# Attention scores from split halves: three fp32r passes in place of fp32 matmuls, in a hybrid decoder block on one core

## The chip, the cores and the metric

The kernel runs on one core of a Trainium2 chip. A core has a matrix engine (TensorE, PE in the profile; PEld is its loading of weights), a vector engine (VectorE, DVE), a scalar engine (ScalarE, ACT), GpSimd (POOL), and a sync engine (SP) which issues most of the transfers here. PE writes only to PSUM, eight banks of 128 partitions by 512 fp32 values; ACT and DVE read PSUM and move results to SBUF. The engines run side by side and wait for each other at semaphores. The metric is the device time of one execution in microseconds, as the median of the runs shown.

## What is computed

A decoder block over 512 tokens of width 1024: an attention branch and a diagonal state-space branch from one projection, gated and mixed, then an MLP with squared ReLU. The change touches the attention branch, which takes the difference of two softmax maps per head:

```python
# N_HEADS 8, HEAD_DIM 64, V_DIM 128, two maps m per head, Q_BLOCK 128
s = jnp.einsum('bhmqd,bhmkd->bhmqk', q_blk, k).astype(jnp.float32) * scale
s = s + bias[None, :, None]
s = jnp.where((rel >= 0)[None, None, None], s, -jnp.inf)
p = jax.nn.softmax(s, axis=-1)
w = p[:, :, 0] - lam * p[:, :, 1]
return jnp.einsum('bhqk,bhkv->bhqv', w.astype(v.dtype), v)
```

Everything is fp32 at the interface.

## The kernel before

One hand-written program for each engine. Large matrix products run as three passes in fp32r: both operands are split into a high half, rounded to fp32r, and a low half, the remainder, and `mm3` adds high x high, high x low and low x high (lines 1621 to 1623). Weights come in units of 128 x 1024 values through a ring of four buffers: SP loads `raw`, ACT writes `w_hi` (line 605), DVE writes `w_lo` by a subtraction (line 985), PE uses both.

The attention stage walks 32 blocks n, four blocks i of 128 queries for each head h. A block attends to the 128 (i + 1) keys at or before it, so its widths are 128, 256, 384 and 512. The order in a block is written out by hand, each engine for itself:

- PE, `scores(n)` (line 1888): for each of the two maps one fp32 matmul with a contraction of 64 rows, map 0 from partitions 0 to 63 of `qT` and `kT`, map 1 from 64 to 127, into PSUM banks 0 and 1. Behind it in the same block comes half of a projection of q or k for the next head (`qk_part`, 12 matmuls of `mm3`, bank 4), then the transposes of the finished weights of the block before (`turn_w`, line 1897), and in blocks 1 to 16 a readout of the state-space branch (lines 1822, 1825). The value matmuls of two blocks before (`pv`, line 1907) stand ahead of or behind the scores or behind the projection, depending on i.
- DVE, `pre(n)` (line 1274): adds the bias and takes the maximum out of PSUM; `post(n)` (lines 1284 to 1289) combines the two maps. In the second block of a head it also gates the output of the head before (`gate_o`, line 1297).
- ACT: the exponentials (line 718), `w_hi`, the copy of the transposed weights (`copy_wT`, line 727), and in the second and the fourth block of a head the copy of the finished q or k from PSUM (`copy_qk`, line 711).

The next head's q is projected in blocks 0 and 1 of a head and copied in block 1, its k in blocks 2 and 3 and copied in block 3. PE's next use of bank 4 waits for that copy, and the first scores of a head wait for the copy of its k. Before the loop the first head's q and k are projected (units U_QK and U_QK + 1) and copied in the same way; DVE finishes the `w_lo` subtractions up to unit U_QK + 3 and the gates (line 1257) and then enters the loop.

Of the kernel before, what the change touches and what calls it, by code (L numbers as in the profile page):

```python
# [25 lines left out]
F32 = mybir.dt.float32  # L26
F32R = mybir.dt.float32r

P = 128
SEQ, D_MODEL = 512, 1024  # L30
N_HEADS, HEAD_DIM, V_DIM = 8, 64, 128
# [7 lines left out]
TOK = SEQ // P  # L39
# [27 lines left out]
B_SCORE, B_WT, B_O, B_QK, B_Y, B_S, B_T = 0, 2, 3, 4, 5, 4, 4  # L67
# [13 lines left out]
def build(nc, x, g_mix, w_in, lambda_q1, lambda_k1, lambda_q2, lambda_k2, subln_g, rel_bias,  # L81
# [4 lines left out]
    at = {"next": base}  # L86

    def sb(name, shape, dt=F32, offset=None):

        size = 4 * int(np.prod(shape[1:]))  # L90
        if offset is None:
            offset = at["next"]
            at["next"] += (size + 31) // 32 * 32
        at[name] = offset
        return nc.alloc_sbuf_tensor_at(name, list(shape), dt, offset=offset)

    def sem(name):
        return ctx.enter_context(nc.semaphore(name))
# [13 lines left out]
    UTc = sb("UTc", [P, PAIRS, P])  # L112
    CL = sb("CL", [P, 2, PAIRS, CHUNK + 1, SSM_GROUP])
    S = sb("S", [P, 2, PAIRS, CHUNKS])
    qT = sb("qT", [P, 2, SEQ])
    kT = sb("kT", [P, 2, SEQ])
    bias = sb("bias", [P, 2, SEQ])
    Pm = sb("Pm", [P, 2, 2, SEQ])
    wT = sb("wT", [P, 2, SEQ])
# [47 lines left out]
    taps = sb("taps", [P, UT, TAPS * SSM_GROUP], offset=at["S"])  # L167
    toep = sb("toep", [P, SSM_GROUPS, P], offset=at["BT"])

    u_pairs = sb("u_pairs", [P, PAIRS, CHUNK, SSM_GROUP], offset=at["u_sb"])  # L170
    y_rows = sb("y_rows", [P, TOK, PAIRS, 2, SSM_GROUP], offset=at["u_sb"])
    em = sb("em", [P, 2, PAIRS, CHUNKS // 2], offset=pt + 16384)
# [26 lines left out]
    ps = ctx.enter_context(nc.psum_tensor("ps", [P, 8, 512], F32))  # L199
# [40 lines left out]
    y_turned = sem("y_turned"); gelu_done = sem("gelu_done")  # L240
    gT_hi_done = sem("gT_hi_done"); gT_lo_done = sem("gT_lo_done")

    qk_copied = sem("qk_copied")
    score_ready = sem("score_ready"); score_read = sem("score_read"); nmax_ready = sem("nmax_ready")
    exp_done = sem("exp_done"); att_step = sem("att_step"); wT_ready = sem("wT_ready")
    wT_copied = sem("wT_copied"); pv_done = sem("pv_done"); o_squared = sem("o_squared")
# [102 lines left out]
    def qk_bank(v):  # L349

        return B_SCORE if v == 1 else B_QK
# [585 lines left out]
    def _(dve):  # L937
# [10 lines left out]
        TT, TS, STT = nc.vector.tensor_tensor, nc.vector.tensor_scalar, nc.vector.scalar_tensor_tensor  # L948
# [58 lines left out]
        for j in range(2):  # L1007
# [22 lines left out]
            op1=ALU.max).then_inc(args_ready, 1)  # L1030
# [72 lines left out]
        for n in (1, 2, 4):  # L1103
            q = [powers[:, n, ri, :].unsqueeze(1).to_broadcast([P, n, PAIRS]) for ri in range(2)]
# [26 lines left out]
        for ri in range(2):  # L1131
            for g2 in range(2):
                rows, cols = slice(64 * g2, 64 * g2 + 64), slice(16 * g2, 16 * g2 + 16)
# [22 lines left out]
            op0=ALU.mult, op1=ALU.subtract).then_inc(CL_done, 2)  # L1156
# [54 lines left out]
        for b in range(UT):  # L1211
            at0 = taps[:, b, own:own + SSM_GROUP]
            STT(out=at0, in0=eye16[:, :], scalar=d_col[:, b:b + 1], in1=at0, op0=ALU.mult,
                op1=ALU.add).then_inc(taps_set, 1)
# [51 lines left out]
        def pre(n):  # L1266
# [11 lines left out]
            dve.wait_ge(score_read, 2 * n + 2)  # L1278
            TS(nmx[:, n % 2, :], mx[:, n % 2, :], -1.0, None, ALU.mult).then_inc(nmax_ready, 1)  # L1279

        def post(n):
            L = P * (n % TOK + 1)
            dve.wait_ge(exp_done, 2 * n + 2)
            nc.vector.reciprocal(rinv[:, n % 8, :], sums[:, n % 2, :]).then_inc(att_step, 1)
            dve.wait_ge(att_step, 3 * n + 1)
            STT(out=cfac[:, n % 2, :], in0=rinv[:, n % 8, 1:2], scalar=sums[:, n % 2, 0:1], in1=nlam[:, 0:1],
                op0=ALU.mult, op1=ALU.mult).then_inc(att_step, 1)
            dve.wait_ge(att_step, 3 * n + 2)
            STT(out=Pm[:, n % 2, 0, 0:L], in0=Pm[:, n % 2, 1, 0:L], scalar=cfac[:, n % 2, :],
                in1=Pm[:, n % 2, 0, 0:L], op0=ALU.mult, op1=ALU.add).then_inc(att_step, 1)  # L1290

        def gate_o(h):
            dve.wait_ge(o_squared, TOK * (h + 1))
            for i in range(TOK):
# [2 lines left out]
                STT(out=g, in0=ps[:, B_O, P * i:P * i + P], scalar=rinv[:, n % 8, 0:1], in1=g,  # L1297
                    op0=ALU.mult, op1=ALU.mult).then_inc(o_gated, 1)

        dve.wait_ge(gates_done, 2 * TOK)  # L1300
        for n in range(BLOCKS + 2):
            h, i = n // TOK, n % TOK
            if n < BLOCKS:
                pre(n)
                if n:
                    split_lo_to(max(slot_units(n - 1) + [U_GS + 3 if n == BLOCKS - 4 else 0]) + 1)
                post(n)
            if n == BLOCKS:
                split_lo_to(U_GS + 6)
            if i == 1 and h >= 1:  # L1310
                gate_o(h - 1)
# [306 lines left out]
    def _(pe):  # L1618
# [241 lines left out]
        def qk_part(v, part):  # L1860
            u = U_QK + v
            if part == 0:
                pe.wait_ge(w_lo_done, u + 1)
                if v == 1:
                    pe.wait_ge(nat_copied, 3 * TOK + 1)
                elif v:
                    pe.wait_ge(qk_copied, 1 if v == 2 else v)
                else:
                    pe.wait_ge(drive_read, 4)
            mm = col_mm(u, qk_bank(v), range(4 * part, 4 * part + 4))  # L1870
            if part:
                unit_done(mm)
# [5 lines left out]
        def scores(n):  # L1878
            h, i = n // TOK, n % TOK
            L = P * (i + 1)  # L1880
            pe.wait_ge(qk_copied, 2 * h + 2)
            if n == 0:
                pe.wait_ge(nat_copied, 4 * TOK)
            else:
                pe.wait_ge(score_read, 2 * n)
            for m in range(2):
                rows = slice(HEAD_DIM * m, HEAD_DIM * m + HEAD_DIM)
                mm = nc.tensor.matmul(ps[:, B_SCORE + m, 0:L], qT[rows, h % 2, P * i:P * i + P],  # L1888
                                      kT[rows, h % 2, 0:L], start=True, stop=True)
            mm.then_inc(score_ready, 1)  # L1890

        def turn_w(n):
# [171 lines left out]
```

## Time and profile before

| | |
|---|---|
| median of 3 runs | 792.7 us (792.36 to 793.46) |
| profiled execution | 796.2 us, span from first to last instruction 794.4 us |
| PE busy in the span | 758.7 us (96%) |
| DVE busy | 535.2 us (67%) |
| ACT busy | 357.5 us (45%) |
| chain that ended last, by engine | PE 75%, DVE 11%, DMA 5%, ACT 4% |
| score matmuls (line 1888) on that chain | 3% of the span |

The profile is of one execution. PE's busy time says when it had matmuls in flight, not that they ran at full rate. The chain is followed back from the last instruction through whatever released each step. A row of the timeline gives the start and length of an instruction (or of several alike, with their count), and in brackets how long the engine had idled before it and who ended that. Attention fills the stretch from 160.7 to about 338 us.

### The profile page before, as it was taken

To read this page: it belongs to the slowest core of one execution; us is meant where nothing else is said; L and a number is where in the kernel's file an instruction comes from. 1 tells how busy PE (TensorE), PEld (TensorE's weight loads), DVE (VectorE), ACT (ScalarE), POOL (GpSimd) and SP (SyncE) were. 2 spreads that over 40 slices of the span, in tenths; PEclk is the share of its full clock that TensorE was granted. 3 is DMA by queue.
4 is the path that set the end of the run, shared out by engine and by line. 5 is a ranking of instruction groups with operands and counts; after the bars stand their busy time and mean duration, and the time that the engine had idled before them with its cause. 6 is when DMAs were issued, how large, how long until landed. Compare 5 with 4: busy or idle time off the path is not lost.

```text
span 794.4 us, 9991 instructions
## 1 busy us (share of the span) xinstructions
PE 758.7 (96%) x3754; PEld 612.8 (77%) x3754; DVE 535.2 (67%) x957; ACT 357.5 (45%) x626; POOL 20.1 (3%) x24
## 2 busy tenths in 40 slices
PE   6999699999999999999999999999999999999993
PEld 5878588767777777888878888788888888888883
DVE  4689798655555664354763458975887498758897
ACT  8422352145555554463421554533444345335543
POOL 3110000000000100000000000000000000000002
PEclk9999899999999999999999999999999999999997
DMA  7676659912222532134524322083208420733002
GB/s 244 205 159 116 125 135 173 177 50 65 67 67 67 173 120 79 54 106 162 177 79 139 106 80 80 1 233 111 80 0 212 133 80 0 195 130 99 1 1 106
DMA packets 92208, 87.17 MB, mean 110 GB/s; under 512 B 9644, under 2 KB 67680, under 8 KB 92160
## 3 DMA queue, kind: packets, MB, share of 16 engines
q1 hardware_dynamic: 90560, 82.85, 37.8%
q10 hardware_dynamic: 1600, 3.68, 3.0%
q8 instruction: 30, 0.49, 0.3%
q14 instruction: 18, 0.15, 0.1%
HBM read 77.11 MB, written 7.31 MB: 106 GB/s over the span
## 4 chain that ended last, share of the span: by engine, by line
PE 75%; DVE 11%; DMA 5%; ACT 4%; issue 3%; SPq 1%; ACTq 0%; DVEq 0%
PE ps L1621 22%; PE ps L1622 21%; PE ps L1623 21%; DMA raw<-in_w_in 4%; PE ps L1907 3%; PE ps L1888 3%; PE ps L1897 1%; DVE w_lo L1385 1%; DVE w_lo L985 1%; PE ps L1694 1%; PE ps L1822 1%; SPq L462 1%; PE ps L1699 1%; DVE fr L1398 1%; DVE rt L1234 1%
## 5 line engine op out<-in xcount | busy, mean ns | idle before, releaser
L1621 PE MATMUL ps<-hT_hi,w_hi 128*128 128x512 f32 x384 | 153.3, 399 | 0.8 <-DVE hT_lo L957 0.3
L1623 PE MATMUL ps<-hT_hi,w_lo 128*128 128x512 f32 x384 | 150.5, 392 | 0.0
L1622 PE MATMUL ps<-hT_lo,w_hi 128*128 128x512 f32 x384 | 150.2, 391 | 0.0
L1621 PE MATMUL ps<-w_hi,hT_hi 128*128 128x512 f32 x288 | 114.2, 396 | 0.8 <-DVE hT_lo L957 0.7
L1622 PE MATMUL ps<-w_lo,hT_hi 128*128 128x512 f32 x288 | 112.3, 390 | 0.0
L1623 PE MATMUL ps<-w_hi,hT_lo 128*128 128x512 f32 x288 | 112.2, 390 | 0.0
L833 ACT ACTIVATE w_hi<-raw 128x1024 fp32r<-128x1024 f32 x78 | 81.7, 1052 | 58.5 <-PE ps L1623 58.5
L1385 DVE TENSOR_TENSOR w_lo<-raw,w_hi 128x1024 fp32r<-128x1024 f32 x78 | 94.1, 1219 | 16.7 <-ACT w_hi L833 15.8
L605 ACT ACTIVATE w_hi<-raw 128x1024 fp32r<-128x1024 f32 x62 | 64.7, 1056 | 86.6 <-PE ps L1623 45.5
L1621 PE MATMUL ps<-w_hi,fa_hi 128*128 128x512 f32 x224 | 87.4, 390 | 1.3 <-DVE fa_lo L1408 1.2
L1621 PEld LDWEIGHTS ps<-hT_hi,w_hi 128*128 128x128 f32 x384 | 72.5, 189 | 20.9 <-issue 5.2
L985 DVE TENSOR_TENSOR w_lo<-raw,w_hi 128x1024 fp32r<-128x1024 f32 x58 | 70.2, 1220 | 26.3 <-ACT w_hi L605 25.9
L1622 PE MATMUL ps<-w_lo,fa_hi 128*128 128x512 f32 x224 | 87.2, 389 | 0.0
L1623 PE MATMUL ps<-w_hi,fa_lo 128*128 128x512 f32 x224 | 87.1, 389 | 0.0
L1623 PEld LDWEIGHTS ps<-hT_hi,w_lo 128*128 128x128 f32 x384 | 72.5, 189 | 15.6
L1622 PEld LDWEIGHTS ps<-hT_lo,w_hi 128*128 128x128 f32 x384 | 72.5, 189 | 14.1
L1621 PEld LDWEIGHTS ps<-w_hi,hT_hi 128*128 128x128 f32 x288 | 54.2, 188 | 13.3 <-POOL w_lo L557 0.9
L1623 PEld LDWEIGHTS ps<-w_hi,hT_lo 128*128 128x128 f32 x288 | 54.2, 188 | 11.6
L1622 PEld LDWEIGHTS ps<-w_lo,hT_hi 128*128 128x128 f32 x288 | 54.3, 188 | 10.6
L718 ACT ACTIVATE Pm<-Pm,nmx 128x128 f32<-128x128 f32 (+3 forms) x64 | 35.5, 556 | 56.5 <-DVE nmx L1279 56.5
L1274 DVE CUSTOM_DVE_ANT_0 Pm<-ps,bias 128x128 f32<-128x128 f32 (+3 forms) x64 | 28.8, 488 | 42.9 <-PE ps L1888 42.9
L1621 PEld LDWEIGHTS ps<-w_hi,fa_hi 128*128 128x128 f32 x224 | 42.1, 188 | 10.9 <-DVE fa_lo L1408 1.6
(253 smaller groups left out, 979.9 us busy)
## 6 DMA issues: line engine op xcount, KB each, us to landing
raw<-in_w SPq DMA_DIRECT2D x64, 512.0 KB, 4.2
raw<-in_w_in SPq DMA_DIRECT2D x44, 512.0 KB, 6.4
raw<-in_w_glu SPq DMA_DIRECT2D x8, 512.0 KB, 4.1
raw<-in_w_out SPq DMA_DIRECT2D x8, 512.0 KB, 3.9
frow_dram<-frow ACTq DMA_DIRECT2D x1, 2560.0 KB
mixA<-in_x SPq DMA_DIRECT2D x4, 512.0 KB, 4.7
bias<-frow_dram SPq DMA_DIRECT2D x8, 256.0 KB, 2.8
toep<-taps_dram SPq DMA_DIRECT2D x8, 256.0 KB, 12.9
```

Of the source, the lines that this page charges most:

```text
L462: sp.dma_start(Sx[64 * ri:64 * ri + 64, g2, :, :], S[64 * g2:64 * g2 + 64, ri, :, :]).then_inc(S_turned, 16)
L605: nc.scalar.activation(w_hi[:, u % RING, :], raw[:, u % RING, :], ACT.Identity).then_inc(w_hi_done, 1)
L718: nc.scalar.activation(Pm[:, n % 2, m, 0:L], Pm[:, n % 2, m, 0:L], ACT.Exp, bias=nmx[:, n % 2, m:m + 1], accum_out=sums[:, n % 2, m:m + 1] ...
L833: nc.scalar.activation(w_hi[:, g % RING, :], src, ACT.Identity).then_inc(w_hi_done, 1)
L985: TT(w_lo[:, u % RING, :], raw[:, u % RING, :], w_hi[:, u % RING, :].bitcast(F32), ALU.subtract).then_inc(w_lo_done, 1)
L1274: nc.vector.tensor_tensor_reduce(out=Pm[:, n % 2, m, 0:L], in0=ps[:, B_SCORE + m, 0:L], in1=bias[:, h % 2, SEQ - L:SEQ], scale=1.0, scalar ...
L1385: TT(w_lo[:, g % RING, :], src, w_hi[:, g % RING, :].bitcast(F32), ALU.subtract).then_inc(w_lo_done, 1)
L1621: nc.tensor.matmul(dst, a_hi, b_hi, start=start, stop=False)
L1622: nc.tensor.matmul(dst, a_hi, b_lo, start=False, stop=False)
L1623: return nc.tensor.matmul(dst, a_lo, b_hi, start=False, stop=stop)
L1888: mm = nc.tensor.matmul(ps[:, B_SCORE + m, 0:L], qT[rows, h % 2, P * i:P * i + P], kT[rows, h % 2, 0:L], start=True, stop=True)
L1907: mm = nc.tensor.matmul(ps[:, B_O, P * i:P * i + P], wT[:, n % 2, P * j:P * j + P], V[:, j, V_DIM * h:V_DIM * h + V_DIM], start=(j == 0), ...
```

## The change

`qT` and `kT` become fp32r tiles, so ACT's copy of q and k writes the high halves. A new DVE step `qk_split(v)` reads the same PSUM bank once more, subtracts the high half and writes the low half to a new tile `qk_lo`, which lies where the scan's states `S` were. The first two splits stand on DVE ahead of the loop, the others behind `post` in the second and the fourth block of a head, ahead of `gate_o`. PE waits for the split instead of the copy, for the scores and for the next use of the projection's bank. `scores` runs three passes over the two maps, with the map as the inner loop.

```diff
-    qT = sb("qT", [P, 2, SEQ])
-    kT = sb("kT", [P, 2, SEQ])
+    qT = sb("qT", [P, 2, SEQ], F32R)
+    kT = sb("kT", [P, 2, SEQ], F32R)
...
+    qk_lo = sb("qk_lo", [P, 2, 2, SEQ], F32R, offset=at["S"])
...
+        def qk_split(v):
+            h, hi = v // 2, (qT, kT)[v % 2]
+            if v == 0:
+                dve.wait_ge(S_turned, 64)
+            if h >= 2:
+                dve.wait_ge(score_ready, TOK * (h - 1))
+            dve.wait_ge(qk_copied, v + 1)
+            STT(out=qk_lo[:, v % 2, h % 2, :], in0=ps[:, qk_bank(v), :], scalar=(HEAD_DIM ** -0.5 if v % 2 == 0 else 1.0),
+                in1=hi[:, h % 2, :].bitcast(F32), op0=ALU.mult, op1=ALU.subtract).then_inc(qk_lo_done, 1)
...
+        for v in range(2):
+            qk_split(v)
         dve.wait_ge(gates_done, 2 * TOK)
         for n in range(BLOCKS + 2):
...
                 post(n)
+            if i % 2 == 1 and h < N_HEADS - 1:
+                qk_split(2 * (h + 1) + i // 2)
             if n == BLOCKS:
                 split_lo_to(U_GS + 6)
             if i == 1 and h >= 1:
...
                 elif v:
-                    pe.wait_ge(qk_copied, 1 if v == 2 else v)
+                    pe.wait_ge(qk_lo_done, 1 if v == 2 else v)
...
-            pe.wait_ge(qk_copied, 2 * h + 2)
+            pe.wait_ge(qk_lo_done, 2 * h + 2)
...
-            for m in range(2):
-                rows = slice(HEAD_DIM * m, HEAD_DIM * m + HEAD_DIM)
-                mm = nc.tensor.matmul(ps[:, B_SCORE + m, 0:L], qT[rows, h % 2, P * i:P * i + P],
-                                      kT[rows, h % 2, 0:L], start=True, stop=True)
+            tile = slice(P * i, P * i + P)
+            q_hi, q_lo, k_hi, k_lo = qT[:, h % 2, tile], qk_lo[:, 0, h % 2, tile], kT[:, h % 2, 0:L], qk_lo[:, 1, h % 2, 0:L]
+            for n_pass, (q, k) in enumerate(((q_hi, k_hi), (q_lo, k_hi), (q_hi, k_lo))):
+                for m in range(2):
+                    rows = slice(HEAD_DIM * m, HEAD_DIM * m + HEAD_DIM)
+                    mm = nc.tensor.matmul(ps[:, B_SCORE + m, 0:L], q[rows], k[rows], start=(n_pass == 0), stop=(n_pass == 2))
```

On DVE, at the start of attention, the loop's first bias step (the ISA row, which writes `Pm` and `mx`) follows the last `w_lo` subtraction directly. Before:

```order
L1257 SCALAR_TENSOR_TENSOR mixA<-mixA,gsub 128x512 [waits nat_copied] x4
L985 TENSOR_TENSOR w_lo<-raw,w_hi 128x1024 [waits w_hi_done]
L1274 ISA Pm,mx<-ps,bias 128x128 [waits bias_in0,score_ready,gates_done]
L1274 ISA mx 128x1
L1274 ISA Pm,mx<-ps,bias 128x128
```

After:

```order
L1258 SCALAR_TENSOR_TENSOR mixA<-mixA,gsub 128x512 [waits nat_copied] x4
L986 TENSOR_TENSOR w_lo<-raw,w_hi 128x1024 [waits w_hi_done]
L1289 SCALAR_TENSOR_TENSOR qk_lo<-ps,qT 128x512 [waits qk_copied,S_turned]
L1289 SCALAR_TENSOR_TENSOR qk_lo<-ps,kT 128x512 [waits qk_copied]
L1275 ISA Pm,mx<-ps,bias 128x128 [waits bias_in0,score_ready,gates_done]
```

Both splits of the first head stand between the subtraction and the loop.

On DVE, in the middle of a head, from the end of `post` of its second block (`Pm`) over `gate_o` (`mixA`) to the bias step of its third. Before:

```order
L1289 SCALAR_TENSOR_TENSOR Pm<-Pm,cfac 128x256 [waits att_step]
L1297 SCALAR_TENSOR_TENSOR mixA<-ps,rinv,mixA 128x128 [waits o_squared]
L1297 SCALAR_TENSOR_TENSOR mixA<-ps,rinv,mixA 128x128 x3
L1274 ISA Pm,mx<-ps,bias 128x384 [waits wT_ready,bias_in1,score_ready]
L1274 ISA mx 128x1
```

After:

```order
L1300 SCALAR_TENSOR_TENSOR Pm<-Pm,cfac 128x256 [waits att_step]
L1289 SCALAR_TENSOR_TENSOR qk_lo<-ps,qT 128x512 [waits qk_copied,score_ready]
L1308 SCALAR_TENSOR_TENSOR mixA<-ps,rinv,mixA 128x128 [waits o_squared]
L1308 SCALAR_TENSOR_TENSOR mixA<-ps,rinv,mixA 128x128 x3
L1275 ISA Pm,mx<-ps,bias 128x384 [waits wT_ready,bias_in1,score_ready]
```

The split, which waits for ACT's copy, stands ahead of the gating and of the next bias step.

On PE, the first score block and the projection's first matmul behind it. Before:

```order
L1888 MATMUL ps<-kT,qT 128x128 [waits nat_copied,qk_copied]
L1888 MATMUL ps<-kT,qT 128x128
L1621 MATMUL ps<-hT_hi,w_hi 128x512 [waits qk_copied,w_lo_done]
L1622 MATMUL ps<-hT_lo,w_hi 128x512
L1623 MATMUL ps<-hT_hi,w_lo 128x512
```

After:

```order
L1906 MATMUL ps<-kT,qT 128x128 [waits nat_copied,qk_lo_done]
L1906 MATMUL ps<-kT,qT 128x128
L1906 MATMUL ps<-kT,qk_lo 128x128 x2
L1906 MATMUL ps<-qk_lo,qT 128x128 x2
L1636 MATMUL ps<-hT_hi,w_hi 128x512 [waits qk_lo_done,w_lo_done]
```

Two instructions become six, and both waits for the copy become waits for DVE.

## Rows read from the trace of the kernel before

**Rows 1.** Busy time by stretch: us, PE, PEld, DVE, ACT, POOL, PE's clock, DMA.

```profile
161.00:165.00 4.00, 4.00 (x14) 3.05 (x13) 1.77 (x9) 1.82 (x5) 0.00 (x0) 0.57 0.34 99
165.00:251.00 86.00, 86.00 (x520) 62.93 (x519) 47.11 (x156) 45.39 (x130) 0.00 (x0) 1.00 0.23 62
...
338.00:389.00 51.00, 50.94 (x227) 42.14 (x227) 29.10 (x51) 22.45 (x33) 0.00 (x0) 1.00 0.42 145
```

**Rows 2.** Chain that ended last, attention stage: start us, us, what.

```profile
163.02 0.43 PE ps L1622
...
170.03 0.84 PE ps L1888 x4
...
172.00 0.23 PE ps L1622
...
174.86 1.06 PE ps L1888 x4
...
181.18 0.42 PE ps L1888 x4
```

**Rows 3.** Timeline inside one score block of 512 columns, PE: start us, us, instruction.

```profile
195.52 0.70 PE L1888 MATMUL ps<-kT,qT 64*128 64x512 f32 x2
...
196.05 0.60 PE L1888 MATMUL ps<-kT,qT 64*128 64x512 f32 x2
```

**Rows 4.** Timeline at the start of attention: PE, ACT, DVE.

```profile
160.71 0.49 PE L1888 MATMUL ps<-kT,qT 64*128 64x128 f32 x4 [3.73 <-ACT kT L711]
...
160.08 0.58 ACT L711 ACTIVATE kT<-ps 128x512 f32<-128x512 f32 x1
...
160.21 1.22 DVE L985 TENSOR_TENSOR w_lo<-raw,w_hi 128x1024 fp32r<-128x1024 f32 x1 [1.88 <-ACT w_hi L605]
161.36 0.29 DVE L1274 CUSTOM_DVE_ANT_0 Pm<-ps,bias 128x128 f32<-128x128 f32 x1
```

**Rows 5.** Timeline at a change of head, from the second head to the third.

```profile
200.26 0.75 DVE L1289 SCALAR_TENSOR_TENSOR Pm<-Pm,cfac 128x512 f32<-128x512 f32 x1
...
200.81 0.59 ACT L711 ACTIVATE kT<-ps 128x512 f32<-128x512 f32 x1
...
201.84 0.49 PE L1888 MATMUL ps<-kT,qT 64*128 64x128 f32 x4
```

**Rows 6.** Timeline in the middle of a head with readout work.

```profile
210.94 1.12 DVE L1297 SCALAR_TENSOR_TENSOR mixA<-ps,rinv,mixA 128x128 f32<-128x128 f32 x4 [0.88 <-ACT osq L741]
...
211.12 0.59 ACT L711 ACTIVATE qT<-ps 128x512 f32<-128x512 f32 x1
...
212.27 0.50 PE L1621 MATMUL ps<-hT_hi,w_hi 128*128 128x512 f32 x1
...
212.39 0.56 DVE L1274 CUSTOM_DVE_ANT_0 Pm<-ps,bias 128x384 f32<-128x384 f32 x1 [0.32 <-PE ps L1888]
...
215.83 0.36 ACT L727 ACTIVATE wT<-ps 128x256 f32<-128x256 f32 x1
...
217.30 0.49 PE L1907 MATMUL ps<-V,wT 128*128 128x128 f32 x2
```

**Rows 7.** Timeline in the middle of a head without readout work.

```profile
271.49 1.13 DVE L1297 SCALAR_TENSOR_TENSOR mixA<-ps,rinv,mixA 128x128 f32<-128x128 f32 x4 [0.88 <-ACT osq L741]
...
271.77 0.59 ACT L711 ACTIVATE qT<-ps 128x512 f32<-128x512 f32 x1
272.50 0.47 PE L1621 MATMUL ps<-hT_hi,w_hi 128*128 128x512 f32 x1
272.54 0.55 DVE L1274 CUSTOM_DVE_ANT_0 Pm<-ps,bias 128x384 f32<-128x384 f32 x1
...
275.98 0.38 ACT L727 ACTIVATE wT<-ps 128x256 f32<-128x256 f32 x1
276.94 0.49 PE L1907 MATMUL ps<-V,wT 128*128 128x128 f32 x2
```

**Rows 8.** One line's instructions: line 957 on DVE, ns min/median/max, first and last start.

```profile
L957 DVE SCALAR_TENSOR_TENSOR hT_lo<-ps,cols,hT_hi x16: 740/743/752, 12.6 to 455.3; 128x512 fp32r<-128x512 f32 x16
```

More of the change, by code:

```diff
@@ L241, in build @@
     gT_hi_done = sem("gT_hi_done"); gT_lo_done = sem("gT_lo_done")
-    qk_copied = sem("qk_copied")
+    qk_copied = sem("qk_copied"); qk_lo_done = sem("qk_lo_done")
     score_ready = sem("score_ready"); score_read = sem("score_read"); nmax_ready = sem("nmax_ready")
```

## The prediction

> **What bounds the kernel now.** I read the busy times by stretch first, because a change in the attention stage is worth what that stage's last wait makes of it. Between 165 and 251 us PE is busy for all 86.00 us, and in the stage behind attention, 338 to 389, for 50.94 of 51 [rows 1]: PE sets the pace in both, and what it loses or gains in attention I carry to the end one for one. Then I read the chain of waits for the price of a score block. Its four records take 0.42, 0.84 and 1.06 us for 128, 384 and 512 columns, against 0.23 for one 512-column matmul of the projections [rows 2]. That is 0.21 fixed plus 0.21 for each 128 columns, so 0.64 at 256. The timeline inside one block says what the four records are: two start together at 195.52, two together at 196.05 [rows 3]. So the two maps are side by side on the array already, each as two fp32 records, and a pair streams at 1.06 - 0.21 = 0.85 for two pairs, 0.43 each at 512 columns; the 0.53 between the pairs is this 0.43 and a first weight load of 0.11.
>
> Last, three places on the timeline where q and k pass from PSUM to the scores: the start of attention [rows 4], the change of head [rows 5], and the middle of a head, once with readout work on PE [rows 6] and once without [rows 7].
>
> **Score matmuls.** Two fp32 pairs become three fp32r pairs. No row shows an fp32r matmul on half the rows. The nearest row is the projections' fp32r step of 0.23 at 512 columns [rows 2], half the fp32 pair; the other bound is the fp32 pair itself, 0.43. I take 0.23, since operand type is what sets that step in these rows and pairs already share the array: 0.21 + 3 x 0.23 = 0.90 at 512 columns (0.16 less), 0.73 at 384 (0.11 less), 0.56 at 256 (0.08 less). At 128 columns the stream is shorter than a weight load of 0.11, and three loads, a stream and the 0.1 of draining make 0.47 (0.05 more). Per head that is 0.30 less: 2.4 us in eight heads, if all of it were on the path.
>
> **The new step on DVE.** Every q or k tile now also passes through a DVE instruction, after ACT's copy, and PE waits for that instead of the copy, both for the scores and for the next projection's bank. The rows have its twin: PSUM and an SBUF tile to fp32r, 128x512, 743 ns [rows 8]; hand-over between engines costs about 0.03 on either side. There are 16. What they cost is read at each place.
>
> Start of attention, once: ACT's k copy starts at 160.08 and takes 0.58, PE starts scores at 160.71. DVE starts the w_lo subtraction (1.22) at 160.21 and its next instruction at 161.36 [rows 4]. The two new steps stand behind that subtraction: 161.36 + 0.74 + 0.74 less an overlap of 0.08 is 162.76, scores at 162.80, **2.1 us** later. PE has been idle for 3.7 us here, and the rows behind show a granted clock of 0.57 between 161 and 165, the lower level for most of it, with matmul steps of 0.43 instead of 0.23 [rows 1, 2]. That costs about 1.7 us now. A longer idle can swallow part of that stretch or bring a second one; I leave it as it is and keep 1.7 either way for the range.
>
> Change of head (last block of a head to the first of the next), 7 times: ACT's k copy runs from 200.81 to 201.40, DVE has ended its last step of the block at 201.01, PE starts scores at 201.84 [rows 5]. With the split: 201.40 + 0.03 + 0.74 + 0.03 = 202.20, so PE waits and is **0.37** late; 2.6 us. The copy itself is anchored to PE's transposes ahead of it, so no gain elsewhere shortens this.
>
> Middle of a head, heads 1 to 4 (with readout), 4 times: ACT's q copy ends at 211.71, so the split ends at 212.48 and PE's next projection starts at 212.51 instead of 212.27 [rows 6]. The 0.11 saved on the 384-column scores just ahead is lost in that wait. DVE's gating of the head before (1.12, from 210.94) now stands behind the split, and behind it the block's bias step, which moves from 212.39 to about 213.45. ACT's exponentials, its w_hi and its weight copy for the block before follow: from 215.83 + 0.36 to 217.26. PE reaches the value matmuls that need it at 217.30 + 0.24 - 0.16 = 217.38, just behind. So this place costs **0.08** in all, the gain of the 512-column scores used up in it; 0.3 us.
>
> Middle of a head, heads 5 to 7 (no readout), 3 times: the q copy ends at 272.36 and PE's projection starts at 272.50, waiting already. With the split it starts 0.67 later. Gating moves from 271.49 to 273.06, and the bias step, which follows it directly at 272.54, moves by the same 1.57. ACT's weight copy moves from 275.98 to 277.55 and ends at 277.93; the value matmuls, at 276.94 now, start at 277.97: **1.03** late [rows 7]. PE would have been there at 277.43, so ACT is what is late next; 3.1 us.
>
> The other blocks: 128 columns cost 8 x 0.05 = 0.4. At 256 columns heads 1 to 4 keep the gain, 4 x 0.08 = 0.3; in the later ones the value matmuls behind wait for ACT's copy anyway. The last head has no split after it and keeps 0.16 to 0.2 at its widest block. The type changes of q and k are put at nothing. So is the first split's new wait for the transfers out of the scan's tile, where the low halves go: I take it as met by 161.36, and if it were not, the start term would grow by what is missing.
>
> **Sum:** 2.1 + 2.6 + 0.3 + 3.1 + 0.4 - 0.3 - 0.2 = 8.0 us. The profiled execution took 796.2 us (span 794.4), so it would become 804.2; the median of the runs is 792.7, 3.5 lower, and moves by the same 8.0: **800.7 us**.
>
> The trace speaks for a rule of the Trainium skill that speaks against this change. TensorEngine Tiling (Array Packing), section Performance Considerations, says that tiling speeds up TensorE but not the evacuation of PSUM, which may become the bottleneck. Here the reading of q and k out of PSUM grows from one pass to two in a row. Counting TensorE alone the sum would be a gain of 2.4 us; with the reading it is the 8.0 above.
>
> **Rivals.** (1) The fp32r pairs are not faster than fp32 pairs, because the two maps run one after the other in this type or the half-row form streams at the fp32 rate; this is the change that doesn't do what it says. The order of the fp32 pairs [rows 3] speaks against it, no row excludes it. A block then takes 0.21 + 3 x 0.43 = 1.49 at 512 columns, 1.17, 0.85 and 0.53. Over the forecast: 0.5 for the narrow blocks, 1.2 and 0.3 at 256, 0.4 at 384 where the split no longer covers it, 2.4 and 0.3 at 512, 1.0 in the last head: 6.1, so 806.8 us.
>
> (2) The weights of a second pass do not load under the first, so each block shows two more loads of 0.11. Against it: the second fp32 pair starts 0.53 after the first, which leaves room for one visible load, not two [rows 3]. Price: 0.8, 1.2, 0.9 and 0.5 over the forecast, 804.1 us. TensorE: Matmul & The Clock Gate of the Trainium skill, Part 3, has such a rule: a weight load overlaps a running matmul only where the row group differs; by it the time would be that of this rival, and the trace does not agree.
>
> (3) Faster: the split is covered. If PE's true arrival at the scores is later than its records show, by more than the 0.77 that the split and its hand-over add, no wait arises at the change of head or in the middle, and the start is covered by the DMA that ends late there. Then all gains count: 8 x 0.30 = 2.4 off, 790.3 us. With the start's 2.1 kept it would be 792.4, no change. It decides from a slack of 0.77; the rows show 0.44 at the change of head, 0.56 with readout and 0.14 without [rows 5 to 7].
>
> **Numbers.** Forecast 0.72, rival 1 0.10, rival 2 0.05, rival 3 0.13 (0.08 with the start covered, 0.05 without). The forecast's own low end: slow clock swallowed (1.7), ACT's copy not late in heads 5 to 7 (1.1), a split of 0.69 (0.8): 4.4 over the median, 797.1. Its high end, with a second slow stretch, is 802.4; rivals 1 and 2 are beyond and carry the range to 807. I give 797 to 807, which leaves out rival 3 and little else. Slower by over 0.2% (1.6 us, about what a measurement of this kernel can tell from no change): 0.87; within it 0.05; faster 0.08.
>
> **What would show it.** Six score records in place of four, in pairs that start together, some 0.9 us for 512 columns: score term. PE idle ahead of the first scores, put down to DVE's low halves, near 162.8: start term. Idle time of PE before the first scores of a head and before the projection in its middle, released by the low halves: the 0.37 and 0.24 to 0.67. Value matmuls waiting for ACT's weight copy in heads 5 to 7 and each of these heads longer by some 1.4 us: the 1.03 and the 0.37. The forecast is wrong if DVE's new steps end before PE arrives, if they take much less than 0.7, or if PE idles elsewhere in attention.

## The result, and the profile after

The changed kernel took 803.1 us as the median (797.8 to 806.4), beside 792.7 for the kernel before in the same comparison. The medians are 10.4 apart; the ratio over all runs is 1.0114, with a 95% interval of 1.0092 to 1.0137: 9.0 us slower (7.3 to 10.9), and this is the difference used below. The forecast was 8.0 slower, 800.7. The time alone would suit rival 2 (804.1) as well; the traces tell them apart. The profiled execution took 801.2 us, 5.0 more than that of before; where the other 4 are is told below.

The head of the page of after (busy us, share of the span, instructions):

```profile
span 799.4 us, 10148 instructions
...
PE 756.4 (95%) x3818; PEld 617.0 (77%) x3818; DVE 544.6 (68%) x973; ACT 357.8 (45%) x626; POOL 20.1 (3%) x24
```

The span is 5.0 longer and PE is 2.3 busy us shorter: PE does its work in less time and stands idle more.

Busy time by stretch in after, with the columns of [rows 1] (PE, PEld, DVE, ACT, POOL, PE's clock, DMA):

```profile
161.00:165.00 4.00, 4.00 (x15) 2.69 (x14) 0.94 (x4) 1.39 (x4) 0.00 (x0) 0.62 0.01 4
165.00:251.00 86.00, 83.00 (x542) 64.06 (x541) 51.41 (x162) 45.08 (x128) 0.00 (x0) 1.00 0.22 62
251.00:301.00 50.00, 43.51 (x241) 33.19 (x239) 29.98 (x98) 27.57 (x82) 2.28 (x4) 1.00 0.38 116
```

The third stretch in before:

```profile
251.00:301.00 50.00, 47.68 (x240) 34.56 (x239) 30.55 (x99) 30.41 (x86) 2.29 (x4) 1.00 0.40 119
```

PE was busy for all 86 us of the second stretch before [rows 1]; now 3.0 of them are idle. Of the 50 us of the third, in the heads without readout, 6.5 are idle where it was 2.3. From the end of the last value matmul (334.7 in before, 339.6 in after) to the end of the span it takes 459.7 and 459.8 us, so what attention lost was carried to the end.

The waits of PE around attention (us in total, times, longest), before:

```profile
PE ps L1888 <- ACT kT L711: 3.7, 1, 3.7
PE ps L1907 <- ACT wT L727: 1.9, 3, 0.8
```

and after, where L1636 is the projection, L1906 the scores and L1924 the value matmuls:

```profile
PE ps L1636 <- DVE qk_lo L1289: 5.1, 7, 1.4
PE ps L1906 <- DVE qk_lo L1289: 4.9, 8, 2.5
PE ps L1924 <- ACT wT L728: 2.7, 6, 0.6
```

Seven waits in the middle of a head and eight ahead of a head's first block are all for the low halves: one for each of the sixteen splits, but that the first two share one. Three more waits for ACT's weight copy came with them.

One block of 512 columns on PE's timeline in after, beside [rows 3] (start us, us, instruction; the PEld row is the weight load of the third pass):

```profile
194.67 0.50 PE L1906 MATMUL ps<-kT,qT 64*128 64x512 f32 x2
195.01 0.40 PE L1906 MATMUL ps<-kT,qk_lo 64*128 64x512 f32 x2
195.01 0.19 PEld L1906 LDWEIGHTS ps<-qk_lo,qT 64*128 64x128 f32 x2
195.24 0.40 PE L1906 MATMUL ps<-qk_lo,qT 64*128 64x512 f32 x2
195.57 0.38 PE L1924 MATMUL ps<-V,wT 128*128 128x128 f32 x1
```

The two maps start together in each pass, and the third pass starts 0.23 after the second, as a 512-column matmul of the projections does. From the first start to the value matmul behind is 0.90; it was 1.06. TensorE: Matmul & The Clock Gate of the Trainium skill, Part 3, lets a weight load overlap a running matmul only on another row group. This trace does not agree: each map's second and third weights go to the same 64 rows, the load for the third pass starts at 195.01 together with the second pass's matmuls, and a step of 0.23 leaves no room for a visible load of 0.11.

The start of attention in after, beside [rows 4] (in brackets, idle time ahead and what ended it):

```profile
156.65 1.23 DVE L986 TENSOR_TENSOR w_lo<-raw,w_hi 128x1024 fp32r<-128x1024 f32 x1 [1.82 <-ACT w_hi L606]
...
156.65 0.60 ACT L712 ACTIVATE kT<-ps 128x512 fp32r<-128x512 f32 x1
...
157.79 0.68 DVE L1289 SCALAR_TENSOR_TENSOR qk_lo<-ps,qT 128x512 fp32r<-128x512 f32 x1
158.39 0.68 DVE L1289 SCALAR_TENSOR_TENSOR qk_lo<-ps,kT 128x512 fp32r<-128x512 f32 x1
...
159.12 0.33 PE L1906 MATMUL ps<-kT,qT 64*128 64x128 f32 x2 [2.51 <-DVE qk_lo L1289]
```

Both splits stand behind the `w_lo` subtraction, and scores start 2.47 after the start of ACT's k copy; before it was 0.63 (160.08 to 160.71). The copy itself came 3.43 earlier than in the profiled execution of before: on ACT it stands behind the rounding of a weight unit, which waits for a transfer, and that arrives at times that differ by some us between executions. Here are most of the 4 us: 8.4 lost from the start of the copy to the end of attention, 3.4 won ahead of it, 5.0 in the span.

A change of head in after, at the place of [rows 5]:

```profile
199.79 0.59 ACT L712 ACTIVATE kT<-ps 128x512 fp32r<-128x512 f32 x1
...
200.49 0.69 DVE L1289 SCALAR_TENSOR_TENSOR qk_lo<-ps,kT 128x512 fp32r<-128x512 f32 x1 [0.49 <-ACT kT L712]
...
201.24 0.33 PE L1906 MATMUL ps<-kT,qT 64*128 64x128 f32 x2 [0.35 <-DVE qk_lo L1289]
```

The copy ends at 200.38, the split starts 0.11 later, and scores start 0.86 after the copy's end, where [rows 5] has 0.44.

The middle of a head with readout, at the place of [rows 6]:

```profile
210.48 0.59 ACT L712 ACTIVATE qT<-ps 128x512 fp32r<-128x512 f32 x1
...
211.18 0.69 DVE L1289 SCALAR_TENSOR_TENSOR qk_lo<-ps,qT 128x512 fp32r<-128x512 f32 x1 [1.74 <-ACT qT L712]
211.79 1.11 DVE L1308 SCALAR_TENSOR_TENSOR mixA<-ps,rinv,mixA 128x128 f32<-128x128 f32 x4
...
212.02 0.48 PE L1636 MATMUL ps<-hT_hi,w_hi 128*128 128x512 f32 x1 [0.43 <-DVE qk_lo L1289]
```

and without, at the place of [rows 7]:

```profile
274.11 0.59 ACT L712 ACTIVATE qT<-ps 128x512 fp32r<-128x512 f32 x1
...
274.81 0.69 DVE L1289 SCALAR_TENSOR_TENSOR qk_lo<-ps,qT 128x512 fp32r<-128x512 f32 x1 [1.97 <-ACT qT L712]
...
275.64 0.47 PE L1636 MATMUL ps<-hT_hi,w_hi 128*128 128x512 f32 x1 [1.02 <-DVE qk_lo L1289]
...
276.45 0.55 DVE L1275 CUSTOM_DVE_ANT_0 Pm<-ps,bias 128x384 f32<-128x384 f32 x1
...
279.88 0.36 ACT L728 ACTIVATE wT<-ps 128x256 f32<-128x256 f32 x1
...
280.30 0.60 PE L1924 MATMUL ps<-V,wT 128*128 128x128 f32 x3 [0.31 <-ACT wT L728]
```

In both, DVE idles for 1.7 to 2.0 us ahead of the split, waiting for the copy, with the gating behind it that could have filled a part of this time. Without readout the whole row of steps follows late, and ACT's weight copy ends at 280.24, just ahead of the value matmuls that idled for it.

### The profile page after: what moved, and what is told of

Same layout as the page of the kernel before. It is cut to its first block, busy times and chain, and to the rows that moved or that the text cites. A ratio compares the mean times of both kernels' runs of the same rounds, so it can differ in the third digit from the quotient of the medians.

```text
span 799.4 us, 10148 instructions
## 1 busy us (share of the span) xinstructions
PE 756.4 (95%) x3818; PEld 617.0 (77%) x3818; DVE 544.6 (68%) x973; ACT 357.8 (45%) x626; POOL 20.1 (3%) x24
## 4 chain that ended last, share of the span: by engine, by line
PE 62%; DVE 8%; ACT 6%; issue 4%; ACTq 0%; DVEq 0%
PE ps L1636 19%; PE ps L1638 19%; PE ps L1637 19%; PE ps L1924 2%; PE ps L1906 1%; DVE qk_lo L1289 1%; PE ps L1914 1%; DVE w_lo L1400 1%; ACT osq L742 1%; PE ps L1709 1%; DVE Pm L1275 1%; DVE fr L1413 1%; ACT Pm L719 1%; DVE mixA L1308 1%; DVE mixA L1371 1%
## 5 line engine op out<-in xcount | busy, mean ns | idle before, releaser
L1636 PE MATMUL ps<-hT_hi,w_hi 128*128 128x512 f32 x384 | 153.2, 399 | 5.5 <-DVE qk_lo L1289 5.1
L1636 PE MATMUL ps<-w_hi,hT_hi 128*128 128x512 f32 x288 | 114.2, 396 | 1.2 <-POOL w_lo L558 1.1
L1636 PEld LDWEIGHTS ps<-hT_hi,w_hi 128*128 128x128 f32 x384 | 72.5, 189 | 23.1 <-issue 7.7
L1636 PE MATMUL ps<-w_hi,fa_hi 128*128 128x512 f32 x224 | 87.5, 391 | 1.3 <-DVE fa_lo L1423 1.2
L1636 PEld LDWEIGHTS ps<-w_hi,hT_hi 128*128 128x128 f32 x288 | 54.3, 188 | 13.4 <-POOL w_lo L558 1.3
L1636 PEld LDWEIGHTS ps<-w_hi,fa_hi 128*128 128x128 f32 x224 | 42.1, 188 | 10.9 <-DVE fa_lo L1423 1.6
L853 ACT ACTIVATE fs<-fr 128x512 f32<-128x512 f32 x32 | 20.2, 632 | 67.0 <-DVE fr L1413 67.0
```

The costliest lines, as they stand in the source:

```text
L853: nc.scalar.activation(fs[:, q % 2, n % 2, :], fr[:, n % 2, :], ACT.Square).then_inc(f_sq, 1)
L1636: nc.tensor.matmul(dst, a_hi, b_hi, start=start, stop=False)
```

## The sum, place by place

I measured PE's intervals from the first weight load of one group to that of the next, in both traces, and added them by place. Heads are counted 1 to 8.

| place | before, us | after, us | forecast | measured |
|---|---|---|---|---|
| start: k copy to first scores | 0.63 | 2.47 | +2.1 | +1.84 |
| change of head, 7 times | 6.05 | 8.95 | +2.6 | +2.90 |
| 128-column blocks, 8 | 3.37 | 3.85 | +0.4 | +0.48 |
| 256-column blocks, 8 | 5.43 | 5.02 | -0.3 | -0.41 |
| 384- and 512-column blocks with the waits behind, heads 1 to 4 | 7.62 | 8.34 | +0.3 | +0.72 |
| the same, heads 5 to 7 | 6.14 | 9.55 | +3.1 | +3.41 |
| the same, head 8 | 1.99 | 1.82 | -0.2 | -0.17 |
| sum | | | +8.0 | +8.77 |

The rest of attention is 0.4 shorter (projections 0.2, the steps between transposes and value matmuls 0.2), which gives the 8.4 of the profiled executions. The timed difference is 9.0. The table is of one execution of each kernel; the changes of head and the blocks come out nearly alike in every trace with the same order, the start does not (experiment 4).

## The experiments

Diffs are against the changed kernel unless said otherwise; ratios are to the kernel before, on the same chip (medians 796.2 for experiments 1 to 4, 793.8 for 5 to 7, 794.2 for 8 to 10, 793.3 for 11). The theory was that the waits for the splits cost some 8 to 10 us and that the three passes alone gain; the first rival, that the passes themselves cost.

### 1 and 2. Passes without splits, splits without passes

```diff
-        for v in range(2):
-            qk_split(v)
...
-            pe.wait_ge(qk_lo_done, 2 * h + 2)
+            pe.wait_ge(qk_copied, 2 * h + 2)
...
-            for n_pass, (q, k) in enumerate(((q_hi, k_hi), (q_lo, k_hi), (q_hi, k_lo))):
+            for n_pass, (q, k) in enumerate(((q_hi, k_hi),) * 3):
```

> The score matmuls of the change alone: three fp32r passes, all three with the high halves of q and k, no low halves, no split on DVE, PE waits for ACT's copies as before (the low halves are left out of the computation). Theory W (the passes are cheaper, the loss is PE's waiting for the split on DVE): faster than the kernel before by about 1.5 us (0.5 more for the 128-column blocks, 0.3 less at 256, 0.4 less at 384 in heads 1 to 4, 1.25 less at 512), ratio 0.998; no PE wait for a copy beyond those of before. Rival S (the six score matmuls themselves are what costs, by their weight loads or by a slower form of the type): slower than before by 5 us or more.

Against the kernel before, the second keeps the fp32 matmuls and adds the split and its waits:

```diff
+        for v in range(2):
+            qk_split(v)
...
-            pe.wait_ge(qk_copied, 2 * h + 2)
+            pe.wait_ge(qk_lo_done, 2 * h + 2)
```

> The other half alone: fp32 scores as before, with the new DVE step after each copy of q or k and with PE waiting for it (the low halves are written and not used). Theory W: slower than before by 8 to 11 us: 1.8 at the start, 7 x 0.43 at the change of head, 4 x 0.36 and 3 x about 0.9 in the middle of a head, 3 x 0.2 where ACT's copy of the weights comes late. Rival S: within 2 us of before.

Measured: passes alone 0.9966 (0.9938 to 0.9995), 2.7 us faster; splits alone 1.0120 (1.0082 to 1.0159), 9.6 us slower. In the trace of the first the score blocks with what they wait for sum to 22.84, where before has 24.54, 1.7 less; the blocks take 0.48, 0.55, 0.72 and 0.90. Its waits on PE, then those of the second:

```profile
PE ps L1902 <- ACT kT L712: 2.9, 1, 2.9
PE ps L1920 <- ACT wT L728: 1.9, 3, 0.7
PE ps L1632 <- ACT qT L712: 0.7, 3, 0.2
```

```profile
PE ps L1903 <- DVE qk_lo L1289: 6.7, 8, 4.3
PE ps L1636 <- DVE qk_lo L1289: 4.2, 7, 1.3
```

The waits for the low halves are in the second and not in the first. The passes gain 1.7 by the trace, and the whole loss is the splits'. TensorEngine Tiling (Array Packing) of the Trainium skill, section Performance Considerations, says that tiling speeds up TensorE but not the evacuation of PSUM. Here the tiling was there before and the speed came from the type, so this is a relative of that rule: TensorE gained 1.7 us by the trace, the second pass over PSUM with the waits for it cost 9.6 timed.

### 3. First splits ahead of the last w_lo subtraction

```diff
         gate_a(1)
+        for v in range(2):
+            qk_split(v)
         split_lo_to(U_QK + 4)
...
-        for v in range(2):
-            qk_split(v)
         dve.wait_ge(gates_done, 2 * TOK)
```

> The change with one order of DVE undone: the two splits of the first head stand ahead of the last w_lo subtraction before the loop. Theory W: from the start of ACT's k copy to the first scores 1.4 us instead of 2.5 (0.63 before), so 1.1 us faster than the change, still 7 to 8 us slower than before. Rival (the start is set by the transfer that ends late, the order on DVE does not matter): that distance stays at 2.5 us and the time at that of the change.

Measured: from k copy to scores 1.35 in place of 2.47, as expected, and the rest of attention as in the changed kernel (180.9 for 180.5). So 1.1 of the start term is DVE's order, the subtraction and the split of q ahead of the split of k, and 0.7 is the split of k itself. Timed it is 1.0046 (1.0015 to 1.0078), 3.7 us slower than before where 7 to 8 were expected: a gain over the change of some 5 us, of which the trace shows 1.1. The two intervals leave a gain of 1.1 just possible; that it is more than that, I can't show.

### 4. Gating ahead of the split

```diff
-            if i % 2 == 1 and h < N_HEADS - 1:
-                qk_split(2 * (h + 1) + i // 2)
...
             if i == 1 and h >= 1:
                 gate_o(h - 1)
+            if i % 2 == 1 and h < N_HEADS - 1:
+                qk_split(2 * (h + 1) + i // 2)
```

> The change with the gating of the head before put ahead of the split in the second block of a head. Theory W with ACT late next: the value matmuls in heads 5 to 7 no longer wait for ACT's weight copy (0.38 three times gone), the split ends 0.05 to 0.2 us later and PE's projection with it; in all 0.3 to 0.7 us faster than the change, 8 to 9 us slower than before. Rival (the split alone decides, the gating behind it does not matter): slower than the change by the 0.1 to 0.2 us in each of six heads, 1 us, with the wait for ACT still there.

Measured: 1.0108 (1.0060 to 1.0156), not told apart from the change. Its waits:

```profile
PE ps L1636 <- DVE qk_lo L1289: 5.4, 7, 1.2
PE ps L1906 <- DVE qk_lo L1289: 3.8, 8, 1.4
PE ps L1924 <- ACT wT L728: 1.9, 3, 0.7
```

The three new waits for ACT's copy are gone and the 512-column blocks are all at 0.90 (1.15 less in sum); the projection starts later in heads 2 to 4 (1.37 for 1.20) and a little earlier in head 5, in sum 0.34 more. So the cascade onto ACT in heads 5 to 7 is due to the gating behind the split, and is worth 0.8 net in these blocks. The wait at the projection, which is larger, stays.

The start of this run has the order of the change, but not its price:

```profile
157.89 0.60 ACT L712 ACTIVATE kT<-ps 128x512 fp32r<-128x512 f32 x1 [1.61 <-PE ps L1638]
...
159.26 0.33 PE L1906 MATMUL ps<-kT,qT 64*128 64x128 f32 x2 [1.41 <-DVE qk_lo L1289]
```

Here the weights that ACT rounds ahead of the copy were there before PE had finished k's projection, so the copy waited for PE and not for them, and DVE's subtraction, at 156.31, began 1.6 ahead of the copy. From copy to scores it is 1.37, as in experiment 3. So the start costs the 1.8 of the table only where the transfer ends late, and 0.7 where it does not.

### 5 and 6. Another bank for k, then a later split of q

The projections of q and k share bank 4, so PE waits for each split before the next projection. Experiment 5 gives k bank 7 and leaves the readouts two banks; experiment 6 then moves the split of q behind the third block's `post`; that of k stays behind `post` of the fourth.

```diff
-        return B_SCORE if v == 1 else B_QK
+        return B_SCORE if v == 1 else (B_QK, 7)[v % 2]
...
-        return 5 + b % 3
+        return 5 + b % 2
...
-                    pe.wait_ge(qk_lo_done, 1 if v == 2 else v)
+                    pe.wait_ge(qk_lo_done, max(1, v - 1))
```

> The change with k projected into another PSUM bank (7; the readouts of the state-space branch make do with 5 and 6), so that PE's projection in the middle of a head no longer waits for the split of q. DVE's order stays. Theory W with ACT late next: PE starts that projection 0.4 to 1.4 us earlier, but in heads 5 to 7 the value matmuls then wait that much longer for ACT's weight copy, which stands behind the gating and the bias step; only heads 1 to 4 gain, 0.4 + 3 x 0.2 = 1 us against the change. Rival (the wait for the bank is the whole price of this place): 4 us faster than the change, no longer wait for ACT.

The added edit of 6:

```diff
-            if i % 2 == 1 and h < N_HEADS - 1:
-                qk_split(2 * (h + 1) + i // 2)
+                if i == 2 and h < N_HEADS - 1:
+                    qk_split(2 * (h + 1))
+                if i == 3 and h < N_HEADS - 1:
+                    qk_split(2 * (h + 1) + 1)
```

> As the run with bank 7, and the split of q moved behind the third block of a head, so that neither PE's projection nor the gating and the bias step stand behind it. The split of k and the start stay as in the change. Theory W: both prices of the middle of a head are gone, scores to projection 0.73 us in heads 1 to 4 and 0.9 to 1.0 in heads 5 to 7, no wait of the value matmuls behind: 5 to 5.7 us faster than the change, 3 to 4 us slower than before (1.8 of it at the start, 2.9 at the change of head, less 1.7 for cheaper scores). Rival (DVE has too much work in all in heads 5 to 7, and the wait comes back somewhere else in the head): 1 to 3 us faster than the change.

Measured: 1.0155 (1.0116 to 1.0195) and 1.0040 (1.0015 to 1.0064). The waits of 5:

```profile
PE ps L1924 <- ACT wT L728: 6.8, 9, 1.7
PE ps L1906 <- DVE qk_lo L1289: 6.5, 8, 4.1
```

and of 6:

```profile
PE ps L1908 <- DVE qk_lo L1289: 6.6, 8, 4.2
PE ps L1926 <- ACT wT L728: 1.9, 3, 0.7
```

With bank 7 alone the wait at the projection is gone, and the value matmuls wait for ACT's copy in its place, since DVE's order still delays the bias step and with it ACT: 384- and 512-column blocks sum to 18.7 for 19.7, the 1 us expected, and timed nothing is won: 12.3 us slower than before, with an interval that overlaps that of the change (its profiled execution also has a longer stretch at the lower clock, below). With the split of q moved as well both waits go, and the sum falls to 13.2: 6.5 less than in the changed kernel, and 5.9 timed (1.0114 to 1.0040; 5 to 5.7 expected). Before has 15.75 here, so of the 6.5 the waits had cost 4.0 (the forecast has 3.2 for these blocks) and kept 2.6 of gains from showing. Bank and place on DVE both had to change.

### 7. k copied and split earlier

```diff
+            if i == 3 and h < N_HEADS - 1:
+                copy_qk(2 * (h + 1) + 1)
             if 1 <= n <= BLOCKS:
                 copy_wT(n - 1)
...
+                if i == 3 and h < N_HEADS - 1:
+                    qk_split(2 * (h + 1) + 1)
                 post(n)
```

> The change with the change of head alone repaired: ACT copies k ahead of the weights that it waits for, DVE splits k ahead of the last steps of the block. Theory W: the 0.43 at each change of head are gone (value matmuls to first scores 0.87 us as before, not 1.29), 2.9 us faster than the change. Rival (the later steps of the block are late instead): the wait moves to the transposes or the value matmuls of the next block and less than 1 us is left.

Measured: 1.0096 (1.0064 to 1.0128). The change of head is back at 0.87 (6.06 in sum, 2.9 less), but the step from the transposes to the value matmuls rose from 9.07 to 10.30, since ACT's weight copy now stands behind the copy of k:

```profile
PE ps L1640 <- DVE qk_lo L1291: 5.1, 7, 1.4
PE ps L1928 <- ACT wT L728: 4.2, 10, 0.9
PE ps L1910 <- DVE qk_lo L1291: 3.4, 1, 3.4
```

Seven of the eight waits of the scores are gone, and the waits for ACT's copy grew from 2.7 to 4.2. The net of the two is 1.7, not the 2.9 expected.

### 8 to 10. All of it, with a new start

Experiment 8 puts 3, 6 and 7 together. Experiment 9 adds a start in which ACT copies the first k before it waits for the next unit's weights; 10 is that start alone, on the kernel before, with fp32 scores and no split.

```diff
-        for v in range(2):
-            split_hi(U_QK + v + 2)
-            copy_qk(v)
+        split_hi(U_QK + 2)
+        copy_qk(0)
+        copy_qk(1)
...
-                for u in slot_units(n):
+                for u in ([U_QK + 3] if n == 0 else []) + slot_units(n):
...
-        split_lo_to(U_QK + 4)
```

> All repairs together: k's projection in bank 7, q's split behind the third block, k's copy and split early, the first splits ahead of the last w_lo subtraction. The full three passes. Theory W: no wait for a split inside the loop; against the kernel before 0.7 us more at the start and 1.7 to 2 us less in the score matmuls, so 1 us faster than before, ratio 0.997 to 1.001. Rival (DVE's 16 extra steps cost in any place): 3 us or more slower than before.

> As the run with all repairs, and ACT copies the first head's k before it waits for the weights of the next unit; the w_hi and w_lo of that unit move behind the first exponentials and the second bias step. PE's pause ahead of the first scores (3.7 us in the trace of before) shrinks to about the copy and the split, 1.4 us, and there is then no stretch at the lower clock behind it. Theory: 2 to 4 us faster than the run with all repairs, 3 to 5 us faster than the kernel before. Rival (the unit that comes late stops PE a few blocks later instead): no faster than the run with all repairs.

> The kernel before with that same new order at the start alone, fp32 scores, no split: it tells how much of the run before this one is owed to the start and how much to the passes. Theory: 3 to 4 us faster than the kernel before, and 1.5 to 2 us slower or equal to the run with all repairs and the new start, by the score matmuls less one split at the start. Rival (the pause moves elsewhere): no faster than before.

Measured: 1.0005 (0.9979 to 1.0032), 0.9978 (0.9957 to 0.9999) and 0.9977 (0.9957 to 0.9997). Waits of 9, then of 10:

```profile
PE ps L1927 <- ACT wT L728: 3.3, 7, 1.2
PE ps L1909 <- DVE qk_lo L1273: 1.4, 1, 1.4
```

```profile
PE ps L1906 <- ACT wT L727: 1.9, 3, 0.8
PE ps L1887 <- ACT kT L711: 0.7, 1, 0.7
```

With the waits for the splits moved or hidden but for the one at the start, the passes only draw level. Between first scores and the end of attention 9 takes 171.3 and 10 takes 172.5. The score blocks with the waits behind them are 2.5 less in 9 (1.7 from the passes as in experiment 1, 0.8 from the bank, which also ends the small wait for the copy in heads 5 to 7); the earlier copy of k takes back 1.4 at ACT's weight copies, and the start 0.7 (1.37 from copy to scores for 0.65). The new start brought less than expected: alone 1.8 us against before (3 to 4 expected), and with the repairs 1.7 (3 to 5 expected), which is 2.1 better than experiment 8 (2 to 4 expected). The copy came at 157.3 in both, where the profiled executions of the kernels with the old start had it anywhere from 156.0 to 160.4. Two kernels end 0.2% ahead of before, with intervals that just exclude no change, and one of them keeps the fp32 scores.

### 11. A wait only before the third pass

The low half of k is first needed in the third pass. This is 9 with ACT's old order at the change of head, and PE waiting for k's copy ahead of the block and for its split ahead of the third pass.

```diff
+                if n_pass == 2 and i == 0 and n:
+                    pe.wait_ge(qk_lo_done, 2 * h + 2)
                 for m in range(2):
```

> As the run with all repairs and the new start, but at the change of head ACT's old order (weights first, then k) comes back, and PE waits for the split of k only before the third pass of a head's first block. In the run with all repairs the early copy of k made the value matmuls in the block before wait 0.15 to 0.5 us longer, 1.4 in all; that goes. In its place the first block of a head waits 0.1 to 0.25 us inside, 7 times, 1.2 at most. Theory: attention from the first scores to its end 0.2 to 0.7 us shorter than with all repairs (171.3), ratio to the kernel before 0.994 to 0.999. Rival (a wait inside a block of passes costs more than its length, since the loads and the passes drain there): the first block takes 0.9 us or more in place of 0.48 and attention is longer than 171.3.

Measured: 0.9987 (0.9968 to 1.0006).

```profile
PE ps L1928 <- ACT wT L728: 1.9, 3, 0.8
PE ps L1910 <- ACT kT L712: 1.5, 1, 1.5
```

The waits for ACT's weight copy are back at those of before, and the wait moved into the 128-column block, which takes 0.68 in place of 0.48 (5.21 in sum for 3.85). Between first scores and the end of attention it takes 171.3, as 9 does: a wash, at the upper end of or just above the 170.6 to 171.1 expected.

## Why the prediction was right, point by point

**Direction and mechanism.** Right. The passes are faster on PE, and the splits put a wait of more than this gain at three places that were already the tightest. Experiments 1 and 2 show the two halves apart.

**Score term.** Right to within a hundredth: 0.48, 0.55, 0.72 and 0.90 by trace for 0.47, 0.56, 0.73 and 0.90 (0.72 from experiment 1; in after a wait hides it). At 256 columns the forecast counted four blocks with the gain; the second block of head 5 has it too, hence 0.41 for 0.3. Rival 1 (passes at the fp32 rate) falls with the 0.23 between second and third pass, rival 2 (no load hidden) with the same step, and rival 3 (splits covered) with the fifteen waits that PE shows for them.

**Start.** +1.84 for +2.1. The step was right. About half of what is missing is the size of the split: the twin of [rows 8], at 743 ns, has a column of scalars as its operand, the split one constant, and two splits are 0.12 shorter. The other half belongs to this execution: the subtraction started with the copy, both at 156.65, and 0.13 behind it in [rows 4]. In experiments 2, 5, 6 and 7, with the same order, copy to scores is 2.60, the forecast less the two splits' 0.12; in experiment 4 it is 1.37. The splits of q in after (ns, min/median/max):

```profile
L1289 DVE SCALAR_TENSOR_TENSOR qk_lo<-ps,qT x8: 683/691/692, 157.8 to 295.5; 128x512 fp32r<-128x512 f32 x8
```

The assumption that the wait for the scan's transfers would be met held: the first split starts right behind the subtraction.

**Change of head and middle.** The terms were low: 2.6 for 2.90, and 0.3 for 0.72 in heads 1 to 4. The mis-sized one is the hand-over. I took 0.03 on either side of DVE. The first split of each kind in the loop does start 0.03 behind the copy (its place costs 1.21 and 1.12), but from the third head on, where the split also waits for the scores of an earlier head, long done, it starts 0.11 behind (1.29 and 1.20). Scores start 0.05 behind the split, and a projection, which waits for two semaphores, 0.115 behind. From the copy's end to the projection that is 0.11 + 0.69 + 0.115 = 0.915 against the 0.80 of the forecast, and with the slack of 0.56 [rows 6] the projection is 0.36 late, as measured (1.20 for 0.845), not 0.24; to the scores it is 0.85, and with the slack of 0.44 [rows 5] some 0.42 late, not 0.37. The longer hand-over was there to be read before: in heads 5 to 7, where the projection waits for the copy already, it starts 0.14 behind it [rows 7]. That the number of waits is the cause of the longer hand-over is read from which instructions show it; no run changed it alone.

**Cascade in heads 5 to 7.** Right: the value matmuls wait for ACT's copy there, and experiment 4 removes exactly those three waits. Heads 6 and 7 lose 1.02 each, for 1.03: the projection is later than forecast by the hand-over (0.80 for 0.67), but ACT's copy is what ends last. The 0.3 above the forecast of 3.1 is head 5 alone, where the projection is later still (2.14 for 1.79): its split starts 0.46 after the copy has ended and nothing in the trace says why. ACT copies a readout just then (253.49 to 254.09), but in heads 2 to 4 it does so too, and the split starts in the midst of it. It stands so in experiments 2, 3, 5 and 7 too. This 0.35 stays open.

**Sum.** 8.77 for 8.0 is closer than its terms: the places that came out higher add up to 1.1 and the lower ones, the start and the 256-column blocks, to 0.4. That they offset each other is luck.

**Clock.** Put at no change, with 1.7 either way. Right in the two profiled executions, where the stretch has about the same length: 0.57 and 0.62 granted between 161 and 165.

**What stays open** besides head 5: whether experiment 3 gains more than its trace shows, and if so, why.

## What to carry to other kernels

A cheaper matmul form that needs a second pass over PSUM is priced at the hand-over it lengthens, not at the engine it relieves: look for the slack between the copy and its first user, and where that is under the length of the new step, the step costs the difference each time. Hang the new step so that neither a bank nor an engine's own order makes others wait for it; changing one of the two only moved the wait (experiment 5). And look in the trace whether the gain isn't there already: the two fp32 maps ran side by side before anyone asked for it [rows 3].

## What the runs showed of the hardware

The stretch at the lower clock at the start of attention is in some executions and not in others, and it follows the start. Windows of four us, with the columns of [rows 1], in experiments 5 and 9:

```profile
159.00:163.00 4.00, 4.00 (x14) 3.12 (x13) 1.42 (x8) 1.82 (x5) 0.00 (x0) 0.50 0.02 5
```

```profile
159.00:163.00 4.00, 4.00 (x25) 2.98 (x22) 1.64 (x9) 2.78 (x6) 0.00 (x0) 1.00 0.02 6
```

The granted clock of 0.50 is 1.2 GHz, that of 1.00 is 2.4, and PE did 14 matmuls in the first window and 25 in the second, which runs the same passes. All projections in attention sum to 98.2 to 98.4 us where the stretch is missing (experiments 1, 4 and 8 to 11), to 99.6 to 99.9 where it is there once, and to 100.6 in experiment 5: some 1.5 us of a difference between two profiles can be this alone. PE's idle time just ahead of the first scores sorts them but for one: 0.7 to 1.5 us in experiments 4 and 8 to 11, all without the stretch, 2.5 to 4.3 in before, after and experiments 2, 3 and 5 to 7, all with it, but 2.9 in experiment 1, without. After and experiment 4 are the same program up to the second head, so it is the execution that decides and not the kernel alone. The forecast had 1.7 either way for this stretch; a start that moves by 3 us between executions it did not have. Together they are as large as half of what was to be measured.
